# FFN1's first block of four chunks, its norm weight row spread over the partitions by TensorE, and token groups cut by tiles

### What does this kernel compute?

```python
x = x + 0.5 * swiglu(rmsnorm(x, norm_ffn1), ffn1_gate, ffn1_up, ffn1_down)
h = rmsnorm(x, norm_mix)
# mixing: B * dwconv3(C * u) and trailing means over 2/4/8/16, then W_out
x = x + 0.5 * swiglu(rmsnorm(x, norm_ffn2), ffn2_gate, ffn2_up, ffn2_down)
return rmsnorm(x, norm_final)
# rmsnorm(x, g) = x * rsqrt(mean(x*x) + eps) * g ; swiglu(h) = (silu(h @ w_gate) * (h @ w_up)) @ w_down
# D_MODEL = 1024, D_FF = 2816 = 22 chunks of 128
```

### What was edited?

FFN1's blocks were of 3, 4, 4, 4, 4 and 3 chunks and are of 4, 4, 4, 4, 3 and 3. The 512 KB load of the norm weight as 128 rows becomes a 4 KB load of one row, two f32 matmuls with a column of ones that spread it, and two copies to gbc. Input tile 3 is issued by GpSimd after the first two weight chunks. The first two groups of the first block are cut into pieces of 2, 1, 1 and of 1, 1, 2 tiles where they were cut into halves, and the products aT are tracked by tile and no longer by half. There are 22 fillers where there were 18.

```diff
--- before.py
+++ after.py
@@ -22,11 +22,11 @@
 POOLD = 512
 EPS = 1e-6
 WINDOWS = (2, 4, 8, 16)
-BLOCKS = {1: [[0, 1, 2], [3, 4, 5, 6], [7, 8, 9, 10], [11, 12, 13, 14], [15, 16, 17, 18], [19, 20, 21]],
+BLOCKS = {1: [[0, 1, 2, 3], [4, 5, 6, 7], [8, 9, 10, 11], [12, 13, 14, 15], [16, 17, 18], [19, 20, 21]],
           2: [[0, 1], [2, 3, 4, 5], [6, 7, 8, 9], [10, 11, 12, 13], [14, 15, 16, 17], [18, 19, 20, 21]]}
 NRING = 6
 NHP = 4
-NFILL = 18
+NFILL = 22
 PE_TILES = 10
 SAME_ENG_SYNC = True
 
@@ -286,10 +286,12 @@
     junk = nc.alloc_sbuf_tensor("junk", [128, D], BF16)
     gbc = nc.alloc_sbuf_tensor("gbc", [128, 2, D], F32)
     wsum = nc.alloc_sbuf_tensor("wsum", [128, 4, 256], F32)
-    idf = nc.alloc_sbuf_tensor("idf", [128, 128], F32)
     idb = nc.alloc_sbuf_tensor("idb", [128, 128], BF16)
     stt = nc.alloc_sbuf_tensor("stt", [128, 32], F32)
+    ones = SCR[0:1, 3424:3552]
+    grow = wsum[0:1, :, :].rearrange("p a b -> p (a b)")
     nhalf = nc.alloc_sbuf_tensor("nhalf", [128, 1], F32)
+    idf = SCR[:, 3552:3680]
     deps_t = nc.alloc_sbuf_tensor("deps_t", [128, 1], F32)
     cw = nc.alloc_sbuf_tensor("cw", [128, 16], F32)
     rc = nc.alloc_sbuf_tensor("rc", [128, 16], F32)
@@ -312,7 +314,7 @@
     vhalo = nc.alloc_sbuf_tensor("vhalo", [128, 4, 2], F32)
     Bsb2 = nc.alloc_sbuf_tensor("Bsb2", [128, 256], F32)
     tbuf2 = nc.alloc_sbuf_tensor("tbuf2", [128, 256], F32)
-    FFN_SCR_IDS = [("aT", b, j, h) for b in range(2) for j in range(4) for h in range(2)] + [("sg", 0), ("sg", 1)]
+    FFN_SCR_IDS = [("aT", b, j, q) for b in range(2) for j in range(4) for q in range(4)] + [("sg", 0), ("sg", 1)]
     MIX_SCR_IDS = [("mixT", b, c) for b in range(2) for c in range(8)] + [("Csb",), ("Bsb",), ("tbuf",), ("Sa",), ("Sb",)]
 
     ps = [nc.alloc_psum_tensor("ps%d" % b, [128, 512], F32) for b in range(8)]
@@ -457,24 +459,35 @@
         (norm_B_pe if pe else norm_B)(tt)
 
     load_x(0)
-    load_gbc(0, norm_ffn1)
+    P.op("act", lambda e: e.dma_start(out=grow[:, :], in_=norm_ffn1.rearrange("(o d) -> o d", o=1)),
+         writes=[("grow",)], dma=True, c=420, nbytes=4096)
+    P.op("pool", lambda e: e.memset(ones[:, :], 1.0), writes=[("ones",)], c=90)
     load_x(1)
     load_x(2)
-    load_x(3)
+    for h in range(2):
+        P.op("pe", lambda e, h=h: e.matmul(ps[6 + h][:, 0:512], lhsT=ones[:, :], rhs=grow[:, h * 512:(h + 1) * 512],
+                                           start=True, stop=True),
+             reads=[("ones",), ("grow",)], writes=[("ps", 6 + h)], c=1800)
+        P.op("dve", lambda e, h=h: e.tensor_copy(out=gbc[:, 0, h * 512:(h + 1) * 512], in_=ps[6 + h][:, 0:512]),
+             reads=[("ps", 6 + h)], writes=[("gbc", 0)], c=690)
     load_first("g", 0, after=(xload[0],))
     load_first("u", 0)
+    load_x(3, eng="pool")
     for tt in range(4):
         norm(tt, 0, pe=True)
     load_first("g", 1)
     load_first("u", 1)
-    load_x(4, eng="pool")
-    load_x(5, eng="pool")
     load_first("g", 2)
     load_first("u", 2)
-    for jj in range(3):
+    load_x(4, eng="pool")
+    load_first("g", 3)
+    load_first("u", 3)
+    load_x(5, eng="pool")
+    load_x(6, eng="pool")
+    for jj in range(4):
         load_first("d", jj)
-    load_x(6, after=(first_ops[("u", 2)],))
-    for tt in range(7, NT):
+    load_x(7, after=(first_ops[("u", 3)],))
+    for tt in range(8, NT):
         load_x(tt)
     for i in range(NFILL):
         P.op("pe", warm_up, reads=[("idb",)], writes=[("ps", 5)], c=8 * (107 if i < 7 else 56))
@@ -530,7 +543,7 @@
                                            rhs=hT[:, kc, tok0:tok0 + N], start=(kc == 0), stop=(kc == KC - 1))
                         return ins
                     return pe_fn
-                aids = [("aT", buf, jj, h) for h in range(2) if h * 256 < off + N and h * 256 + 256 > off]
+                aids = [("aT", buf, jj, q) for q in range(off // 128, (off + N) // 128)]
                 P.op("pe", mk(gs, gb), reads=[("ring", gs[0], gs[1] + jj)] + hreads,
                      writes=[("ps", gb)], c=8 * MM[N], after=(d_last[0],) if jj >= hold else ())
                 P.op("pe", mk(us, ub), reads=[("ring", us[0], us[1] + jj)] + hreads,
@@ -561,7 +574,7 @@
                                            rhs=ring_dn(ds)[:, do + jj, dh * 512:(dh + 1) * 512],
                                            start=(jj == 0), stop=(jj == nb - 1))
                         return ins
-                    d_last[0] = P.op("pe", pe_fn, reads=[("ring", ds, do + jj) for jj in range(nb)] + [("aT", buf, jj, ti // 2) for jj in range(nb)],
+                    d_last[0] = P.op("pe", pe_fn, reads=[("ring", ds, do + jj) for jj in range(nb)] + [("aT", buf, jj, ti) for jj in range(nb)],
                          writes=[("ps", db)], c=nb * 216)
                     xs_ = xres[:, tt, dh * 512:(dh + 1) * 512]
                     P.op("dve", lambda e: e.scalar_tensor_tensor(out=xs_, in0=ps[db][:, 0:512], scalar=0.5,
@@ -589,8 +602,10 @@
             for fn_ in pre.get((b, i), []):
                 fn_()
             if f == 1 and b == 0 and i < 2:
-                halves = [ffn_GU_ops(f, b, (g[0] + h * 256, 256, g[2][2 * h:2 * h + 2]), idx % 2, h * 256) for h in range(2)]
-                gu = [u for pair in zip(*halves) for u in pair]
+                cuts = ((0, 2), (2, 3), (3, 4)) if i == 0 else ((0, 1), (1, 2), (2, 4))
+                parts = [ffn_GU_ops(f, b, (g[0] + lo * 128, (hi - lo) * 128, g[2][lo:hi]), idx % 2, lo * 128)
+                         for lo, hi in cuts]
+                gu = [u for pair in zip(*parts) for u in pair]
             else:
                 gu = ffn_GU_ops(f, b, g, idx % 2, hold=2 if last is not None and idx == len(items) - 1 else 99)
             dd = ffn_D_ops(f, *prev) if prev is not None else []
@@ -888,7 +903,8 @@
         out_dmas.append(P.op("act", lambda e: e.dma_start(out=ys[:, 512:1024], in_=xres[:, tt, 512:1024]),
                              reads=[("xl", 1), ("xl", 2)], dma=True, c=420, nbytes=128 * 2048))
 
-    P.alias([("poolb", gi) for gi in range(4)], [("iot",)])
+    P.alias([("poolb", gi) for gi in range(4)], [("iot",), ("ones",)])
+    P.alias([("F", gi) for gi in range(4)], [("grow",)])
 
     pre1 = {}
     for g in range(1, len(FG)):
```

### What did one profiled run look like?

The page is one execution under the profiler, slowest core; times in us unless marked ns, Lnnn a source line. Parts: engine busy times, 40 slices in busy tenths (PEclk is TensorE's granted clock), DMA queues, the critical chain, the costliest instruction groups (busy, mean ns, idle before and its releaser), DMA issues.

```text
span 1193.6 us, 19748 instructions; the slowest of 8 cores (1189.2 to 1193.6 us)
## 1 busy us (share of the span) xinstructions
PE 1172.7 (98%) x6836; PEld 627.0 (53%) x6836; DVE 601.9 (50%) x944; ACT 271.4 (23%) x631; POOL 166.2 (14%) x283
## 2 busy tenths in 40 slices
PE   7899999999999999999999999999999999999997
PEld 7544454454454454476776754445445445445455
DVE  3753343443453345777876746344344334334476
ACT  4611111111101112345544421111111111111233
POOL 4400000000000001335543510000000000000012
PEclk9999999999999999999999999999999999999999
DMA  9879006006004008381320527601501402400123
GB/s 207 236 124 180 7 1 106 1 1 106 1 13 68 1 5 128 63 124 36 51 50 19 115 39 111 102 1 17 91 1 26 81 1 36 72 1 1 46 114 142
DMA packets 71281, 75.31 MB, mean 63 GB/s; under 512 B 45584, under 2 KB 45584, under 8 KB 71184
## 3 DMA queue, kind: packets, MB, share of 16 engines
q0 software_dynamic: 21024, 41.95, 22.4%
q1 hardware_dynamic: 50016, 31.84, 10.3%
q10 hardware_dynamic: 144, 0.26, 0.1%
HBM read 94.15 MB, written 10.03 MB: 87 GB/s over the span
## 4 chain that ended last, share of the span: by engine, by line
PE 93%; DMA 2%; DVE 2%; issue 1%; POOL 1%; ACT 1%; SPq 0%; POOLq 0%; DVEq 0%; ACTq 0%
PE ps L529 54%; PE ps L560 27%; PE ps L634 6%; PE ps L812 4%; PE ps L657 2%; DMA xres<-xp 1%; DMA ring<-w_in 1%; DVE hp L416 0%; POOL wsum L694 0%; POOL scr L699 0%; ACT junk L403 0%; PE ps L440 0%; DVE xres L819 0%; DVE tbuf L772 0%; PE ps L857 0%
## 5 line engine op out<-in xcount | busy, mean ns | idle before, releaser
L529 PE MATMUL ps<-hT,ring 128*128 128x512 bf16 (+2 forms) x3680 | 683.9, 340 | 1.3 <-ACT junk L403 1.2
L529 PEld LDWEIGHTS ps<-hT,ring 128*128 128x128 bf16 x3680 | 334.5, 98 | 332.4 <-issue 5.1
L540 DVE TENSOR_TENSOR scr<-scr,ps 128x512 bf16<-128x512 f32 (+2 forms) x230 | 134.8, 587 | 454.9 <-PE ps L529 449.2
L560 PE MATMUL ps<-ring,scr 128*128 128x512 bf16 x1488 | 354.3, 379 | 1.1 <-DVE xres L567 1.1
L567 DVE SCALAR_TENSOR_TENSOR xres<-ps,xres 128x512 f32<-128x512 f32 x406 | 275.1, 689 | 52.5 <-PE ps L560 45.9
L538 ACT ACTIVATE scr<-ps 128x512 f32<-128x512 f32 (+2 forms) x230 | 118.5, 516 | 757.3 <-PE ps L529 755.4
L560 PEld LDWEIGHTS ps<-ring,scr 128*128 128x128 bf16 x1488 | 143.6, 98 | 164.2 <-issue 2.1
L634 PE MATMUL ps<-hT,ring 128*128 128x256 bf16 (+1 forms) x864 | 94.5, 268 | 0.0
L403 ACT ACTIVATE junk<-xres 128x1024 bf16<-128x1024 f32 x67 | 70.6, 1054 | 77.1 <-DVE xres L567 40.5
L634 PEld LDWEIGHTS ps<-hT,ring 128*128 128x128 bf16 x864 | 81.3, 98 | 12.1 <-issue 0.3
L352 POOL DMA_DIRECT2D ring<-ffn_gate x14 | 10.2, 726 | 506.7 <-PE ps L529 386.9
(11 more groups left out here) (69 smaller groups left out, 307.8 us busy)
## 6 DMA issues: line engine op xcount, KB each, us to landing
ring<-ffn_gate POOLq DMA_DIRECT2D x9, 1024.0 KB, 11.4
ring<-ffn_up POOLq DMA_DIRECT2D x9, 1024.0 KB, 16.2
ring<-ffn_down POOLq DMA_DIRECT2D x9, 1024.0 KB, 10.6
yp<-xres SPq DMA_DIRECT2D x16, 512.0 KB, 2.6
xres<-xp SPq DMA_DIRECT2D x14, 512.0 KB, 10.8
ring<-w_in POOLq DMA_DIRECT2D x4, 1024.0 KB, 12.6
ring<-w_out POOLq DMA_DIRECT2D x2, 1024.0 KB, 18.4
gbc<-norm_ffn SPq DMA_DIRECT2D x2, 512.0 KB, 10.9
```

The lines of the kernel that those rows point to most:

```text
L529: ins = e.matmul(ps[bank][:, 0:N], lhsT=ring_gu(slot[0])[:, slot[1] + jj, kc, :], rhs=hT[:, kc, tok0:tok0 + N], start=(kc == 0), stop=(kc ...
L540: P.op("dve", lambda e: e.tensor_tensor(out=aT[:, buf, jj, off:off + N], in0=sg[:, sk, 0:N], in1=ps[ub][:, 0:N], op=ALU.mult), reads=[("sg ...
L560: ins = e.matmul(ps[db][:, 0:512], lhsT=aT[:, buf, jj, ti * 128:(ti + 1) * 128], rhs=ring_dn(ds)[:, do + jj, dh * 512:(dh + 1) * 512], sta ...
```

### How long did it take before?

| | before |
|---|---|
| time, median of 3 runs | 1193.72 us (1193.25 to 1311.1) |
| time of the profiled execution | 1195.26 us |
| span of its slowest core (core 3) | 1193.6 us |
| spans of the 8 cores | 1189.2 to 1193.6 us |
| PE, DVE, ACT, POOL busy | 98%, 50%, 23%, 14% |
| PE idle before line 440, waiting for line 416, in all | 4.7 us in 5 waits |
| TensorE clock granted, 10 to 20 us | 0.86 of full |
| DMA share, 10 to 40 us | 0.97 to 1.06 |
| PE busy, 60 to 400 us | 340.0 of 340 us |

### What was predicted before the run?

The prediction took TensorE to bound the kernel, busy for 98% of the span, with gains only in the first 60 us. Terms of -2.0, -1.0 and -2.0 us sum to -5.0, giving 1188.7 us, range 1184.5 to 1193.5.

### Did it help?

New time over old: 1.0057, so slower.

The changed kernel takes 1200.32 us (median of six executions) against 1193.82 for the kernel before. The ratio is 1.0057, 95% interval 1.0046 to 1.0068: 0.57% slower. Forecast were 1188.7 us.

A forecast was written before the change was run, and what follows sets the result against it.

The forecast's parts named there:

- First term: Kernel start: without the 512 KB gbc load tile 1 arrives about 2 us sooner, passed on in full: -2.0 us.
- Second term: First 16 matmuls: at full rate 1.8 us for 3.57, four extra fillers closing part of the gap before: -1.0 us.
- Third term: 40 to 60 us: fourth chunk gives tiles a third more PE work in block 0, norms keep up: -2.0 us.
- What was said to cost nothing: Two f32 matmuls and two copies fall where PE runs fillers and DVE idles; smaller pieces keep their rate: no cost.
- The other side: Three more weight loads stand ahead of tile 7, group 1 waits 7 us for its last tiles: 1196 us.

### Why was the prediction wrong?

The forecast was 5.0 us faster, 1188.7 us; the kernel became 6.5 us slower, 1200.3, outside the range of 1184.5 to 1193.5 and on the other side.

**What bounds it, and where.** The prediction held that TensorE sets the time, that the work it must do stays the same, and that only the first 60 us can move the time. That was right: the needed work (all matmuls but the fillers and the spreading of the row, at full clock) comes to 1137.5 us in both kernels, and the whole difference in needed work done stands at 62 us already (31.7 us for 38.6) and is the same at 120.

**First term, an earlier start, -2.0 us: it came to -0.25.** The data came earlier by more than was said: ScalarE began to square tile 1 at 8.11 us for 10.78. The step from there to the first gate matmul failed, 16.82 us for 17.07. VectorE scaled tile 2 (14.38 to 15.66) ahead of copying tile 1's transposes, and TensorE ran tile 2's transposes and a filler ahead of the first piece. These are VectorE's and TensorE's rows of the changed kernel:

```profile
14.38 1.28 DVE L418 SCALAR_TENSOR_TENSOR hp<-xres,stt,gbc 128x1024 bf16<-128x1024 f32 x1 [1.32 <-POOL stt L413]
...
15.59 0.68 DVE L452 COPY hT<-ps 128x1024 bf16<-128x1024 bf16 x1
...
15.93 0.61 PE L442 MATMUL ps<-idb,hp 128*128 128x128 bf16 x8 [0.32 <-DVE hp L418]
...
16.37 0.61 PE L344 MATMUL ps<-idb 128*128 128x128 bf16 x8
...
16.82 1.04 PE L542 MATMUL ps<-hT,ring 128*128 128x256 bf16 x8
```

**Second term, the clock, -1.0 us.** The clock did stay at its full level (2.4 GHz) from 10 to 20 us, 1.00 for 0.86, so the 1.8 us that the first matmuls lost before were saved in this core (three of the eight cores had no such loss before). The extra fillers were not needed for it: with 13 fillers in place of 22, fewer than the 18 before, the clock is 1.00 there too, and TensorE waits 0.94 us ahead of tile 1's transposes, for 2.21 before. And the price of the fillers was left out: nine of the 22 stand between real pieces from 17 to 27 us, at 0.45 us each, 4.0 us in all, and leaving them out gave back 1.6 us of time and 2.3 of mean span (the mean over cores); the prediction put all fillers into waiting time. Then, after waits of 0.60, 0.78 and 1.09 us the granted clock fell to half (1.2 GHz), at a dearer place than before:

```profile
42.40:52.60 10.20, 6.59 (x48) 0.50 1.20 321
```

With PE busy for 6.59 us of that window at half clock, about 3.3 us are lost to it in this core.

**Third term, less idling from 40 to 60 us, -2.0 us: this step failed, and it holds the main cause.** The idea was that a fourth chunk gives each tile more work, so that the norms keep up. The term was too large to begin with: of the 2.7 us that TensorE was idle from 40 to 60 us, 1.8 were waits for the scaling of a tile; the 1.06 us in the second half waited for the additions of the down matmuls, as this row of the kernel before shows:

```profile
55.73 0.81 PE L560 MATMUL ps<-ring,scr 128*128 128x512 bf16 x3 [1.06 <-DVE xres L567]
```

The fourth chunk alone, in the kernel before, neither won nor lost (1193.7 us for 1193.6). From 38 to 50 us PE was busy for 5.92 us, for 10.21 before, and did 3.7 us of needed work for 9.4 (mean of the cores). The transposes of tiles 6 to 9 had to wait for their tiles before as well; then 12 down matmuls and 16 gate and up matmuls of 256 columns stood between them. In the changed kernel the engines' fixed lists have no ready work in front of those transposes: the scheduler took the last down chunk to land at 56 us (it landed at about 43), so all down matmuls and 136 others stand behind the transposes of tile 9, and ScalarE's list has a silu whose input was ready by 38 us behind squares of tiles that arrive later, so that it ran at 47.46. The prediction had no term for this order.

**The main cause of the 6.5 us**, then, is the order of the engines' fixed lists that the other parts of the change bring, not the fourth chunk. Two edits that leave all transfers and all needed work as they are, nine fillers fewer and an earlier estimate for the down chunks, bring the changed kernel from 1200.0 to about 1195.9 us, and its mean span from 1197.3 to 1192.5: 4.8 of the 6.9 us by which it is above the 1190.4 of the kernel before. Alone they bring 2.3 and 3.6 us of mean span. Ranking the norms of tiles 8 to 11 behind the pieces of tiles 4 to 7 brings 2.9; it was not run together with the other two. By parts of the change: the spread row, the moved loads of tiles 3 to 6 and the extra fillers, with three chunks and halves, take 1197.6 us (4.0 more than before); with the cuts by tiles 1199.4 (1.8 more); the fourth chunk adds 0.6. The last 2.1 us of mean span were not tracked down. One candidate was not run alone: with its load behind more weight chunks, tile 5 was squared at 31.4 us, for 25.6 before.

**What was said to cost nothing.** The two f32 matmuls and the two copies: right. They took PE's time from 3.96 to 7.74 us, the second copy ended at 8.53, and tile 0's scaling began at 9.14, released by GpSimd's root. The smaller pieces: their rate is as said (32 matmuls of 128 columns in 1.95 us), but their cost is not in the rate. The prediction looked only at columns; going back to halves returned 2.6 us (1200.0 to 1197.4). My reading is that a bank then covers half as much time while ScalarE is busy elsewhere; the runs show the size, not this reason.

**The other side.** The strongest case against named a wait for the last tiles of group 1 and 1196 us. The place was right: TensorE was idle for 6.1 us from 38 to 50 us. The reason was not: with the fourth chunk taken out again the kernel still took 1199.4 us. In the kernel before, with the fourth chunk alone, the loads did delay tile 6 (squared at 38.5 to 40.9 us in the eight cores, for 32.6 to 34.1) and TensorE had a wait of 3.7 us, and yet the time stayed at 1193.7.

The Trainium skill, "TensorE: Matmul & The Clock Gate", section "The mechanism", says that matmuls start and end strictly in their listed order. The trace agrees: TensorE waited 2.43 us ahead of tile 8's transposes and 1.18 ahead of tile 9's, and the down matmuls, whose last chunk had landed at about 43 us, started at 60.62, behind the 136 matmuls listed ahead of them. By that rule a wait can be filled only with what was listed ahead of it, and what the prediction should have read is the list of the changed kernel.

### What carries over to other kernels?

Where each engine runs a list fixed ahead of time by a cost model, a change to loads or sizes changes the lists too, and that can be worth more than the change: doubling one landing estimate made the kernel before 10.4 us slower with the same instructions and transfers. For each wait in the stretch that a change touches, ask what fills it now and whether it will still stand ahead of the wait. Fillers are free only as long as none stands between pieces that are ready: nine that did took 4.0 us and cost about 2, though the engine waited again further on. Give the parts of a change their prices apart: here the part that the forecast was built on, the fourth chunk, was worth nothing, and the parts taken for free cost 6 us.

### What did the hardware show that I had not expected?

A few short waits sufficed for the clock to fall: in the changed kernel to 0.50 at 42.4 us, after PE had been idle for 2.5 of the 4 us from 38 to 42, in waits of at most 1.09 us, and it stayed there for 10.2 us in this core, four of them with PE busy without a gap (48.3 to 52.5). In the kernel before the clock was 1.00 over the same 12 us, with 1.8 us idle among them.

In the kernel before, the clock of cores 0 to 3 was at 0.81 for 15 us in the mixing stage, with PE busy all the time, and that of cores 4 to 7 was not. These are the windows of core 3 and, below the dots, of core 5:

```profile
683.00:698.00 15.00, 15.00 (x83) 0.81 0.49 97
...
683.00:698.00 15.00, 15.00 (x95) 1.00 0.38 57
```

That is 2.9 us for the slowest core of that execution (15 x 0.19), and part of why its slowest span is only 4.8 us below the one after while the needed work done by 120 us differs by 7. The Trainium skill, "TensorE: Matmul & The Clock Gate", section "Seeing it yourself", tells of a current limit that takes a whole die to 13/16 of the clock and holds it there while the load lasts. The four cores of one die at 0.81 agree with the level; the duration differs, as here it was left after 15 us with the matmuls going on, and the measurement decides.
